# Column tiles of the unit projections split the output columns, and the first gate and up chunk are processed together

## Chip, cores and metric

The kernel runs on all eight cores of one Trainium2 chip. The metric is device time in microseconds of the slowest core, compared by the median of several runs.

## What is computed

One encoder layer over 512 tokens of width 1024, in f32:

```
h = x + 0.5 * SwiGLU_1(RMSNorm(x))
p = RMSNorm(h) @ W_in  ->  q, k, v, f, gate_f, gate_a
y = (sigmoid(gate_f) * (Fourier(f) @ W_fb) + sigmoid(gate_a) * (GQA(q, k, v) @ W_ab)) @ W_out
h = h + y
h = h + CrossAttention(RMSNorm(h), RMSNorm(mem))
h = h + 0.5 * SwiGLU_2(RMSNorm(h))
out = RMSNorm_final(h)
```

SwiGLU is (silu(x W_gate) * (x W_up)) W_down with an inner width of 2816. RMSNorm scales each token's row by the inverse root of the mean of its squares.

## The kernel before, in words

**Split of the work.** Every core computes the first SwiGLU, k, v and f for all 512 tokens, since attention and Fourier transform need them all. From q on, a core computes only for its own 64 tokens: q, both gates, the branch projections, the output, cross attention and the second SwiGLU. Activations lie with features on partitions. Each core reads all the weights, as one stream of 105 chunks of up to 1 MB (128 partitions x 2048 f32), in the order of use.

**Products for all tokens.** These split a weight chunk into a high and a low fp32r part: ScalarE makes `w_hi` (`hi_through`), VectorE makes `w_lo` (`lo_through`, L865), and TensorE does three products per tile (`product`, L354 to L356). The first SwiGLU takes 11 pairs of chunks (gate in `ps_a`, up in `ps_b`), each 48 products per chunk. The row factor of the norm isn't folded into x but applied to the result on VectorE (`gate_t`, `up_t`).

**The head of the kernel.** SyncE issues chunk 0 in quarters, alternating with quarters of x, then chunks 1 and 2. `project_new` runs chunk 0 one k tile after another, as parts of x come in; chunk 1 (up) follows as a whole by `project`, with the matmul that sums the squares over features (`sum_rows`, L1265) in its middle. Of the eight tiles of squares, GpSimd makes and adds four, ScalarE and VectorE the other four.

**Units.** A projection for the 64 own tokens is a unit: activations [128, 64] are stationary and weights stream as plain f32, 512 columns wide, so only 64 output partitions are needed. Even k tiles go to the lower 64 columns of the array and PSUM partitions (LOW), odd k tiles to the upper (HIGH), and the two halves work side by side (`piece`, L1337). Each half holds a partial sum. The result is copied to `unit_sb` [128, 512] (`unit_out`), and `combine` (L1357) adds the halves and turns tokens to columns at once: four matmuls with `pair_ident`, two stacked 64x64 identities, as moving operand. There are 28 units: q0, q1, gf0, gf1, ga0, ga1, yf0, yf1, ya0, ya1, out0, out1, cq, co0, co1, eleven of the second SwiGLU (`ffn2_0` to `ffn2_10`) and down2_0, down2_1. An `ffn2` unit differs: its first chunk is 8 k tiles of 256 gate columns, its second 8 k tiles of 256 up columns, so its matmuls have 256 columns. cq is 256 columns wide and takes two matmuls to combine.

**What sets the order.** Each engine runs its own handwritten order and waits on semaphores. SyncE issues the loads of the stream in order; each waits until the last user of its buffer is done (`chunk_used` of `BEFORE[c]`, L391) or, for buffers that come into being later, on `SLOT_FREE`. Buffers grow from 6 to 19 along the kernel. The load of the second chunk of ya1 (chunk 59) waits for the last piece of f1 on TensorE. The stretch from k to the first attention scores is an exchange among all engines: GpSimd sums the squares of the memory (`mem_sq`, once `mem_early` has landed), then does the rotary steps of k and of q (`head_b`, `head_c`, `kq`); VectorE normalizes k and q (`head_norm`) and makes `w_lo` of f0 and the low parts of k and q; ScalarE makes `k_both` and then `q_hi`; `scores(0)` waits for `q_lo`. In `head_norm(0)` VectorE stops for `take(1)`, which waits for `combine(q1)`.

## Time and profile before

| | us |
|---|---|
| median of 3 runs (lowest, highest) | 616.97 (615.36, 617.08) |
| the profiled execution, its own time | 616.61 |
| span of its slowest core (core 2) | 614.8 |
| spans of the other seven cores | 607.0 to 613.6 |
| TensorE (PE) busy | 584.5 (95%) |
| VectorE (DVE) busy | 255.8 (42%) |
| ScalarE (ACT) busy | 181.1 (29%) |
| GpSimd (POOL) busy | 60.4 (10%) |
| mean granted clock of core 2 | 0.987 |
| read from HBM by core 2 | 105.90 MB, 173 GB/s over the span |

Times in all rows are of core 2, in microseconds from the start of its span. A matmul's record is longer than the distance to the next one, since matmuls are pipelined: 0.39 us records stand 0.23 us apart. One f32 matmul in the source is two records, one fp32r matmul or one transpose is one. PEld is the load of the stationary operand. A row of the timeline gives start, duration, engine, line, operation, result and sources, shapes and count, and in brackets the idle time before it and what ended that.

### The profile page before, as it was taken

The numbers are of one execution on the slowest core, as the hardware profiler recorded it, in microseconds if no ns is written. First come the engines' busy times: TensorE is split into PE (matmuls) and PEld (weight loads), VectorE is DVE, ScalarE is ACT, GpSimd is POOL, SyncE is SP. The second block draws the span as 40 slices with busy tenths as digits, with TensorE's granted clock in tenths as the row PEclk, the third lists the DMA queues.
The fourth block names the chain that finished last, engine by engine and source line by source line (L and its number), as shares of the span: only waits on it lengthen the run. The fifth ranks groups of instructions, "written<-read, shape, count | busy, mean of one in ns | idle before, by whom it ended". The sixth has DMA issues, their size and how long they took to land.

```text
span 614.8 us, 7172 instructions; the slowest of 8 cores (607.0 to 614.8 us)
## 1 busy us (share of the span) xinstructions
PE 584.5 (95%) x3082; PEld 452.9 (74%) x3082; DVE 255.8 (42%) x283; ACT 181.1 (29%) x224; POOL 60.4 (10%) x47
## 2 busy tenths in 40 slices
PE   3899999999999999999999999996999998899996
PEld 2688888888888888888888888575895467766632
DVE  4863535254333224425336534588643223212201
ACT  3642313223112112313115323535534332300010
POOL 4100000000000000000000001098003800000000
PEclk9999999999999999999999999997999998899999
DMA  8951323122333321312113336983819999999993
GB/s 205 322 190 69 136 70 102 52 65 90 102 138 111 113 118 69 138 43 85 44 58 113 138 136 196 323 306 101 286 57 261 291 277 345 340 337 313 330 337 129
DMA packets 17888, 106.63 MB, mean 173 GB/s; under 512 B 2368, under 2 KB 2880, under 8 KB 7360
## 3 DMA queue, kind: packets, MB, share of 16 engines
q1 hardware_dynamic: 16992, 103.39, 51.9%
q10 hardware_dynamic: 864, 2.78, 1.5%
q8 instruction: 24, 0.39, 0.3%
q14 instruction: 8, 0.07, 0.0%
HBM read 105.90 MB, written 0.26 MB: 173 GB/s over the span
## 4 chain that ended last, share of the span: by engine, by line
PE 86%; DMA 6%; DVE 4%; ACT 1%; SPq 1%; issue 1%; DVEq 0%; ACTq 0%
PE ps_b L1337 13%; PE ps_a L354 9%; PE ps_a L356 9%; PE ps_a L355 9%; PE ps_b L354 7%; PE ps_b L356 7%; PE ps_b L355 6%; DMA raw<-stream 6%; PE ps_d L356 4%; PE ps_d L354 4%; PE ps_d L355 4%; PE ps_d L1357 3%; PE ps_c L356 3%; PE ps_c L354 3%; PE ps_c L355 3%; DVE w_lo L860 1%
## 5 line engine op out<-in xcount | busy, mean ns | idle before, releaser
L860 DVE TENSOR_TENSOR w_lo<-raw,w_hi 128x2048 fp32r<-128x2048 f32 (+4 forms) x48 | 92.2, 1930 | 12.7 <-ACT w_hi L529 12.7
L529 ACT ACTIVATE w_hi<-raw 128x2048 fp32r<-128x2048 f32 (+4 forms) x48 | 75.7, 1585 | 52.6 <-PE ps_d L356 24.5
L354 PE MATMUL ps_a<-x_hi,w_hi 128*128 128x512 f32 x192 | 76.3, 397 | 11.3 <-DVE x_lo L877 11.3
L355 PE MATMUL ps_a<-x_lo,w_hi 128*128 128x512 f32 x192 | 75.7, 394 | 0.0
L356 PE MATMUL ps_a<-x_hi,w_lo 128*128 128x512 f32 x192 | 75.5, 393 | 0.0
L354 PE MATMUL ps_b<-x_hi,w_hi 128*128 128x512 f32 x176 | 69.0, 392 | 0.5 <-DVE w_lo L860 0.5
L355 PE MATMUL ps_b<-x_lo,w_hi 128*128 128x512 f32 x176 | 68.5, 389 | 0.0
L356 PE MATMUL ps_b<-x_hi,w_lo 128*128 128x512 f32 x176 | 68.5, 389 | 0.0
L1337 PE MATMUL ps_b<-raw,scaled 128*64 128x256 f32 (+1 forms) x400 | 51.9, 409 | 0.0
L354 PEld LDWEIGHTS ps_a<-x_hi,w_hi 128*128 128x128 f32 x192 | 36.6, 191 | 19.5 <-issue 11.9
L860 DVE TENSOR_TENSOR up_t<-ps_b,row_factor 128x1024 f32<-128x1024 f32 x11 | 13.5, 1225 | 76.5 <-PE ps_b L356 76.5
L355 PEld LDWEIGHTS ps_a<-x_lo,w_hi 128*128 128x128 f32 x192 | 36.6, 191 | 7.9 <-issue 0.2
L356 PEld LDWEIGHTS ps_a<-x_hi,w_lo 128*128 128x128 f32 x192 | 36.6, 191 | 7.7
L1337 PEld LDWEIGHTS ps_b<-raw,scaled 128*64 128x64 f32 x400 | 30.6, 140 | 14.4 <-issue 4.0
L529 ACT ACTIVATE ff_hi<-up_t 128x1024 fp32r<-128x1024 f32 x11 | 11.7, 1063 | 94.0 <-DVE up_t L860 94.0
L354 PEld LDWEIGHTS ps_b<-x_hi,w_hi 128*128 128x128 f32 x176 | 33.0, 188 | 7.9 <-DVE w_lo L860 0.9
L355 PEld LDWEIGHTS ps_b<-x_lo,w_hi 128*128 128x128 f32 x176 | 33.0, 188 | 7.1 <-issue 0.2
L356 PEld LDWEIGHTS ps_b<-x_hi,w_lo 128*128 128x128 f32 x176 | 33.0, 188 | 6.9
L443 POOL COPY h_own<-h 128x512 f32<-128x512 f32 x1 | 1.1, 1064 | 357.0 <-DVE h L971 357.0
L571 ACT ACTIVATE silu_t<-gate_t 128x1024 f32<-128x1024 f32 x11 | 11.7, 1061 | 81.8 <-DVE gate_t L860 81.8
L860 DVE TENSOR_TENSOR gate_t<-ps_a,row_factor 128x1024 f32<-128x1024 f32 x11 | 13.5, 1225 | 52.0 <-PE ps_a L356 51.9
L1357 PEld LDWEIGHTS ps_d<-pair_ident,unit_sb 128*128 128x128 f32 x220 | 27.0, 193 | 10.9 <-issue 8.7
(212 smaller groups left out, 960.7 us busy)
## 6 DMA issues: line engine op xcount, KB each, us to landing
raw<-stream SPq DMA_DIRECT2D x80, 1024.0 KB, 16.9
raw<-stream SPq DMA_DIRECT2D x8, 768.0 KB, 4.9
raw<-stream SPq DMA_DIRECT2D x8, 640.0 KB, 4.2
raw<-stream SPq DMA_DIRECT2D x8, 512.0 KB, 24.5
h<-xT SPq DMA_DIRECT2D x4, 512.0 KB, 10.8
raw<-stream SPq DMA_DIRECT2D x4, 256.0 KB, 9.2
mem_early<-memT ACTq DMA_DIRECT2D x1, 1024.0 KB, 19.9
mem<-memT ACTq DMA_DIRECT2D x1, 1024.0 KB, 10.6
```

The costliest lines, as they stand in the source:

```text
L354: nc.tensor.matmul(out, a[0], b[0], start=start, stop=False)
L355: nc.tensor.matmul(out, a[0], b[1], start=False, stop=False)
L356: return nc.tensor.matmul(out, a[1], b[0], start=False, stop=stop)
L443: nc.gpsimd.tensor_copy(h_own[:, :, :], h[:, :, 0:OWN]).then_inc(S["h_own_kept"], 1)
L529: return nc.scalar.activation(out, in_, ACT.Copy, scale=scale)
L571: nc.scalar.activation(silu_t[:, :, :], gate_t[:, :, :], ACT.Silu).then_inc(S["silu"], 1)
L860: return nc.vector.tensor_tensor(out, a, b, op)
L1337: last = nc.tensor.matmul(unit_bank(u)[(LOW, HIGH)[k % 2], col0:col0 + width], stack[:, k, :], raw[SLOT[c]][:, s], start=k < 2, stop=k >= ...
L1357: last = nc.tensor.matmul(turned_bank(u)[:, i * OWN:(i + 1) * OWN], unit_sb[u % 2][:, i * P:(i + 1) * P], pair_ident[:, :], start=True, st ...
```

## The change

In the diff `_unit` pieces lose their column fields. A unit's k tile is now two matmuls with the same stationary operand: columns 0 to 255 into LOW and 256 to 511 into HIGH (for cq 128 and 128), so that each half holds the finished sum of its columns. `unit_sb` becomes [128, 256], and `combine` is two transposes (one for cq) in place of four (two) matmuls with `pair_ident`, whose load goes. The chunks of an `ffn2` unit become k tiles 0 to 3 and 4 to 7 of gate and up side by side. At the head, quarters of chunk 1 are loaded between those of chunk 0 and x, split in quarters too, and `first_pair_by_k` runs gate and up of each k tile in turn. The second pair uses `ps_c` and `ps_d`, and the summing matmul moves into the middle of its gate chunk. GpSimd's share of the squares goes to ScalarE and VectorE, and the small multiply of `head_gain` moves from the first norm to the second pair.

```diff
def _block(tag, n):
-    _unit(f"{tag}{n}", [(0, 0, 4, 0, BANK, 0), (1, 4, 4, 0, BANK, 0)], [(4, BANK)] * 2, D_TILES)
+    _unit(f"{tag}{n}", [(0, 0, 4), (1, 4, 4)], [(4, BANK)] * 2, D_TILES)
...
 for _j in range(FF_PAIRS):
-    _unit(f"ffn2_{_j}", [(0, 0, D_TILES, 0, COLS, 0), (1, 0, D_TILES, COLS, COLS, 0)], [(D_TILES, COLS)] * 2, D_TILES)
+    _block("ffn2_", _j)
...
-        stat_bank = ps_c[:, 0, :]
+        stat_banks = ps_d[:, 1, :], ps_c[:, 0, :]
         own_stat_bank = ps_c[:, 1, 0:OWN]
         mem_stat_bank = ps_d[:, 1, 0:MEM_LEN]
...
 
         c_score_bank = ps_c[:, 0, :].rearrange("p (t k) -> p t k", k=MEM_LEN)
 
+        def unit_cols(u):
+
+            return (P if kind(u) == "cq" else COLS)
+
         def unit_bank(u):
-            return ps_b[:, u % 2, :]
+            return ps_b[:, u % 2, 0:unit_cols(u)]
 
         def turned_bank(u):
...
         PAIR_OF = {"gf": 0, "ga": 1}
 
 
-        POOL_TILES = range(4)
-        NORM_TILES = [range(len(POOL_TILES), D_TILES), range(D_TILES)]
-        SQUARES = sum(len(tiles) for tiles in NORM_TILES)
-
-        SUM_STEPS = [0, len(NORM_TILES[0]) + 2, len(NORM_TILES[0]) + 2 + 1 + D_TILES]
+        SUM_STEPS = [0, D_TILES + 1, 2 * (D_TILES + 1)]
+
+        def gate_bank(j):
+
+            return ps_c if j == 1 else ps_a
+
+        def up_bank(j):
+            return ps_d if j == 1 else ps_b
 
         block = ctx.enter_context(nc.Block())
...
                 s = slice(QUARTER * p, QUARTER * (p + 1))
                 sp.dma_start(raw[0][:, s], stream[0, :, s]).then_inc(first_loaded[p], 16)
                 sp.dma_start(h[:, 2 * p:2 * p + 2, :], xT[:, 2 * p:2 * p + 2, :]).then_inc(x_loaded[p], 16)
-            load(1)
+                sp.dma_start(raw[1][:, s], stream[1, :, s]).then_inc(second_loaded[p], 16)
             load(2)
+            load(3)
             sp.dma_start(ch_raw[:, :], channel_dft).then_inc(S["tables_loaded"], 16)
             sp.dma_start(dft_raw[:, :, :], position_dft).then_inc(S["tables_loaded"], 16)
             sp.dma_start(ident[:, :], identity).then_inc(S["consts_loaded"], 16)
-            sp.dma_start(pair_ident[:, :], pair_identity).then_inc(S["consts_loaded"], 16)
             sp.dma_start(head_gain[:, 0:2], head_gains).then_inc(S["consts_loaded"], 16)
-            for c in range(3, N_CHUNKS):
+            for c in range(4, N_CHUNKS):
                 load(c)
             sp.wait_ge(S["final_out"], 1)
...
             nc.gpsimd.memset(head_ones[HIGH, HIGH], 1.0).then_inc(S["consts_set"], 1)
 
 
-            pool.wait_ge(S["consts_set"], 4)
-            for n, d in enumerate(POOL_TILES):
-                pool.wait_ge(x_loaded[d // 2], 16)
-                if n >= 1:
-                    pool.wait_ge(S["pool_summed"], n)
-                tt(pool_square[:, :] if n else pool_sum[:, :], h[:, d, :], h[:, d, :], ALU.mult)\
-                    .then_inc(S["pool_squared" if n else "pool_summed"], 1)
-                if n >= 1:
-                    pool.wait_ge(S["pool_squared"], n)
-                    tt(pool_sum[:, :], pool_sum[:, :], pool_square[:, :], ALU.add).then_inc(S["pool_summed"], 1)
-
...
                     act.wait_ge(first_loaded[q], 16)
                     copy(w_hi[0][:, s], raw[0][:, s]).then_inc(first_hi if q < 3 else S["hi_made"], 1)
                 high(d, G_FFN1, (x_loaded[d // 2], 16))
-            made[0] = 1
-            hi_through(1)
-            for d in NORM_TILES[0]:
+                if d % 2 == 0:
+                    act.wait_ge(second_loaded[q], 16)
+                    copy(w_hi[1][:, s], raw[1][:, s]).then_inc(second_hi if q < 3 else S["hi_made"], 1)
+            made[0] = 2
+            for d in range(D_TILES):
                 square(d, 0, (x_loaded[d // 2], 16))
-            hi_through(2)
+                if d == 3:
+                    hi_through(2)
+            hi_through(3)
             act.preload_act_table(ACT.Abs_reciprocal_sqrt)
             root(0)
...
                     dve.wait_ge(*((first_hi, q + 1) if q < 3 else (S["hi_made"], 1)))
                     minus(w_lo[0][:, s], raw[0][:, s], w_hi[0][:, s]).then_inc(first_lo if q < 3 else S["lo_made"], 1)
                 low(d, 0, G_FFN1)
-            made[0] = 1
-            lo_through(1)
-            for d in NORM_TILES[0]:
+                if d % 2 == 0:
+                    dve.wait_ge(*((second_hi, q + 1) if q < 3 else (S["hi_made"], 2)))
+                    minus(w_lo[1][:, s], raw[1][:, s], w_hi[1][:, s]).then_inc(second_lo if q < 3 else S["lo_made"], 1)
+            made[0] = 2
+            for d in range(D_TILES):
                 add_squares(d, 0)
-            dve.wait_ge(S["pool_summed"], len(POOL_TILES))
-            dve.wait_ge(S["n_summed"], SUM_STEPS[1] - 1)
-            tt(square_sum[:, :], square_sum[:, :], pool_sum[:, :], ALU.add).then_inc(S["n_summed"], 1)
-            lo_through(2)
+                if d == 3:
+                    lo_through(2)
+            lo_through(3)
             norm_half(0)
-            dve.wait_ge(S["consts_loaded"], 48)
-            nc.vector.tensor_scalar(head_gain[:, 2:3], head_gain[:, 1:2], SCALE, None, ALU.mult)\
-                .then_inc(S["q_gain_scaled"], 1)
             norm_factor(0)
 
...
                 for j in HALF_PAIRS[half]:
                     c = FIRST[f"gate_up1_{j}"]
                     dve.wait_ge(S["chunk_used"], c + 1)
-                    tt(gate_t[:, :, :], ps_a[:, :, :], rf, ALU.mult).then_inc(S["gate_out"], 1)
+                    tt(gate_t[:, :, :], gate_bank(j)[:, :, :], rf, ALU.mult).then_inc(S["gate_out"], 1)
                     lo_through(c + 2)
                     dve.wait_ge(S["chunk_used"], c + 2)
                     if j >= 1:
                         dve.wait_ge(S["ff_lo"], j)
-                    tt(up_t[:, :, :], ps_b[:, :, :], rf, ALU.mult).then_inc(S["up_out"], 1)
+                    tt(up_t[:, :, :], up_bank(j)[:, :, :], rf, ALU.mult).then_inc(S["up_out"], 1)
                     dve.wait_ge(S["silu"], j + 1)
                     dve.wait_ge(S["up_out"], j + 1)
                     tt(up_t[:, :, :], up_t[:, :, :], silu_t[:, :, :], ALU.mult).then_inc(S["product"], 1)
                     lo_through(c + 3)
                     if j == 1:
+                        dve.wait_ge(S["consts_loaded"], 32)
+                        nc.vector.tensor_scalar(head_gain[:, 2:3], head_gain[:, 1:2], SCALE, None, ALU.mult)\
+                            .then_inc(S["q_gain_scaled"], 1)
                         dve.wait_ge(S["tables_hi"], 2)
...
 
-            def project_new(out, c, n):
+            def first_pair_by_k():
 
                 for k in range(D_TILES):
-                    pe.wait_ge(*((first_lo, k // 2 + 1) if c == 0 and k < 6 else lo_ready(c)))
-                    pe.wait_ge(S["n_lo"], D_TILES * n + k + 1)
+                    pe.wait_ge(*((first_lo, k // 2 + 1) if k < 6 else lo_ready(0)))
+                    pe.wait_ge(S["n_lo"], k + 1)
+                    for m in range(2):
+                        last = product(ps_a[:, m, :], weight(0, k, m), x_part(k), k == 0, k == D_TILES - 1)
+                    if k == D_TILES - 1:
+                        last.then_inc(S["chunk_used"], 1)
+                    pe.wait_ge(*((second_lo, k // 2 + 1) if k < 6 else lo_ready(1)))
+                    for m in range(2):
+                        last = product(ps_b[:, m, :], weight(1, k, m), x_part(k), k == 0, k == D_TILES - 1)
+                    if k == D_TILES - 1:
+                        last.then_inc(S["chunk_used"], 1)
+
+            def project_new(out, c):
+
+                pe.wait_ge(*lo_ready(c))
+                for k in range(D_TILES):
+                    pe.wait_ge(S["n_lo"], D_TILES + k + 1)
                     for m in range(2):
                         last = product(out[:, m, :], weight(c, k, m), x_part(k), k == 0, k == D_TILES - 1)
                     if k == D_TILES - 1:
                         last.then_inc(S["chunk_used"], 1)
-                    if n == 1 and k == 5:
+                    if k == 5:
                         sum_rows(1)
 
...
                     if j == 0:
-                        project_new(ps_a, c, 0)
-                        project(ps_b, c + 1, lambda: sum_rows(0))
+                        first_pair_by_k()
+                    elif j == 1:
+                        project(ps_c, c, lambda: sum_rows(0))
+                        project(ps_d, c + 1, lambda: pe.wait_ge(S["n_neg_half"], 1))
                     else:
-                        pe.wait_ge(S["gate_out"], j)
+                        pe.wait_ge(S["gate_out"], j - (j == 2))
                         project(ps_a, c)
-                        pe.wait_ge(S["up_out"], j)
+                        pe.wait_ge(S["up_out"], j - (j == 2))
                         project(ps_b, c + 1)
+                if half == 0:
+                    pe.wait_ge(S["up_out"], 2)
                 for p in range(DOWN_PAIRS):
                     out = (ps_c, ps_d)[p % 2]
...
             def piece(u, i, ready=()):
 
                 _, pieces, k_tiles = UNITS[u]
                 stack = UNIT_STACK[kind(u)]
-                c, k0, nk, col0, width, before = pieces[i]
+                c, k0, nk = pieces[i]
+                cols = unit_cols(u)
+                skipped = sum(n for other, _, n in pieces[:i] if other == c)
                 if i == 0 and u >= 2:
                     pe.wait_ge(S["unit_out"], u - 1)
-                pe.wait_ge(raw_loaded[SLOT[c]], 16 * (USE[c] - (SLOT[c] == 0)))
+                pe.wait_ge(raw_loaded[SLOT[c]], 16 * (USE[c] - (SLOT[c] < 2)))
                 for k in range(k0, k0 + nk):
                     for semaphore, value, at_k in ready:
-                        if k == at_k and col0 == 0:
+                        if k == at_k:
                             pe.wait_ge(S[semaphore], value)
-                    s = slice((before + k - k0) * width, (before + k - k0 + 1) * width)
-                    last = nc.tensor.matmul(unit_bank(u)[(LOW, HIGH)[k % 2], col0:col0 + width], stack[:, k, :],
-                                            raw[SLOT[c]][:, s], start=k < 2, stop=k >= k_tiles - 2)
+                    for half, rows in enumerate((LOW, HIGH)):
+                        first = (2 * (skipped + k - k0) + half) * cols
+                        last = nc.tensor.matmul(unit_bank(u)[rows, :], stack[:, k, :], raw[SLOT[c]][:, first:first + cols],
+                                                start=k == 0, stop=k == k_tiles - 1)
                 if i == len(pieces) - 1 or pieces[i + 1][0] != c:
                     last.then_inc(S["chunk_used"], 1)
...
                     pe.wait_ge(*taken_at(u - 1))
-                for i in range(2 if kind(u) == "cq" else 4):
-                    last = nc.tensor.matmul(turned_bank(u)[:, i * OWN:(i + 1) * OWN],
-                                            unit_sb[u % 2][:, i * P:(i + 1) * P], pair_ident[:, :],
-                                            start=True, stop=True)
+                n = unit_cols(u) // P
+                turned = turned_bank(u)[:, 0:2 * n * OWN].rearrange("p (h i t) -> p h i t", i=n, t=OWN)
+                for i in range(n):
+                    last = nc.tensor.transpose(turned[:, :, i, :], unit_sb[u % 2][:, i * P:(i + 1) * P], ident[:, :])
                 last.then_inc(S["turned"], 1)
 
             U = UNIT
             pe.wait_ge(S["up_out"], FF_PAIRS)
...
                *column_chunks(a["w_cv"][0]), *column_chunks(a["w_co"][0], BANK),
-               *gate_up(a["w2_gate"][0], a["w2_up"][0], range(FF_PAIRS)),
+               *blocks(np.stack([a[f"w2_{n}"][0].reshape(D_MODEL, FF_PAIRS, COLS) for n in ("gate", "up")], axis=2)
+                       .reshape(D_MODEL, 2 * D_FF)),
```

## Rows read from the trace of the kernel before

**Rows 1.** The page, part 4: shares of the chain that ended last, by engine.
```profile
PE 86%; DMA 6%; DVE 4%; ACT 1%; SPq 1%; issue 1%; DVEq 0%; ACTq 0%
```

**Rows 2.** Busy time by stretch: stretch, length, engines, then clock, DMA share, GB/s.
```profile
37.00:375.00 338.00, 338.00 (x1493) 279.98 (x1492) 139.74 (x110) 90.22 (x74) 0.00 (x0) 1.00 0.29 97
445.00:460.00 15.00, 15.00 (x124) 14.69 (x123) 6.27 (x13) 5.32 (x14) 0.00 (x0) 1.00 0.19 76
460.00:605.00 145.00, 137.99 (x960) 87.58 (x959) 32.29 (x71) 33.58 (x65) 18.50 (x15) 0.98 0.98 312
510.00:515.00 5.00, 2.31 (x14) 1.85 (x11) 2.90 (x5) 1.91 (x3) 0.00 (x0) 0.80 1.01 342
590.00:595.00 5.00, 3.55 (x18) 1.12 (x16) 0.00 (x0) 0.60 (x1) 0.00 (x0) 1.00 0.99 334
```

**Rows 3.** The chain of waits at its end: start, duration, what.
```profile
579.62 25.70 DMA raw<-stream
...
605.36 1.08 PE ps_b L1337 x4
606.44 1.03 PE ps_c L1551 x8
607.48 0.91 PE ps_d L1357 x8
```

**Rows 4.** SyncE's waits from 450 to 462 us: in total, times, longest.
```profile
SPq L397 <- PE ps_a L356: 18.6, 1, 18.6
```

**Rows 5.** Timeline of SyncE's queue around the end of that wait.
```profile
459.55 1.28 SPq L397 DMA_DIRECT2D raw<-stream  x3
```

**Rows 6.** Timeline of the first pair, TensorE and VectorE.
```profile
8.75 2.39 DVE L877 SCALAR_TENSOR_TENSOR x_lo<-h,gain,x_hi 128x512 fp32r<-128x512 f32 x2 [0.89 <-ACT x_hi L529]
...
17.45 0.39 PE L356 MATMUL ps_a<-x_hi,w_lo 128*128 128x512 f32 x1
19.25 0.47 PE L354 MATMUL ps_a<-x_hi,w_hi 128*128 128x512 f32 x1 [1.42 <-DVE x_lo L877]
...
20.30 1.40 DVE L877 SCALAR_TENSOR_TENSOR x_lo<-h,gain,x_hi 128x512 fp32r<-128x512 f32 x2
...
24.59 0.39 PE L356 MATMUL ps_a<-x_hi,w_lo 128*128 128x512 f32 x1
25.43 0.50 PE L354 MATMUL ps_b<-x_hi,w_hi 128*128 128x512 f32 x1 [0.46 <-DVE w_lo L860]
```

**Rows 7.** Groups of instructions: VectorE's step on a finished gate chunk.
```profile
L860 DVE TENSOR_TENSOR gate_t<-ps_a,row_factor 128x1024 f32<-128x1024 f32 x11 | 13.5, 1225 | 52.0 <-PE ps_a L356 51.9
```

**Rows 8.** The chain of waits: units, combines (L1357) and transposes (L1460).
```profile
436.13 0.87 PE ps_c L1460 x8
437.00 3.58 PE ps_b L1337 x16
...
446.84 0.84 PE ps_d L1357 x8
...
537.47 1.04 PE ps_d L1357 x8
538.51 3.60 PE ps_b L1337 x32
```

**Rows 9.** Timeline of VectorE, from k to the first scores.
```profile
401.23 0.42 DVE L1004 COPY kq<-ps_d 128x256 f32<-128x256 f32 x1 [2.20 <-PE ps_d L1357]
...
426.79 2.16 DVE L860 TENSOR_TENSOR q_lo<-kq,q_hi 64x512 fp32r<-64x512 f32 x2 [0.67 <-ACT q_hi L529]
```

**Rows 10.** Timeline of GpSimd, same stretch.
```profile
398.14 4.36 POOL L421 TENSOR_TENSOR mem_sq<-mem_early 128x2048 f32<-128x2048 f32 x1 [18.77 <-DMA mem_early<-memT]
...
414.06 2.67 POOL L421 TENSOR_TENSOR kq<-head_c,head_b 128x1024 f32<-128x1024 f32 x1
417.36 1.27 POOL L421 TENSOR_TENSOR head_b<-head_a,rope_cos 128x512 f32<-128x512 f32 x1 [0.63 <-DVE head_a L995]
```

**Rows 11.** Timeline of ScalarE, same stretch.
```profile
424.16 2.60 ACT L529 ACTIVATE q_hi<-kq 64x512 fp32r<-64x512 f32 x4 [2.45 <-POOL kq L421]
```

More of the change, by code:

```diff
@@ L98 @@
 for _n in range(2):
-    _unit(f"yf{_n}", [(0, 0, GROUPS, 0, BANK, 0)], [(GROUPS, BANK)], GROUPS)
+    _unit(f"yf{_n}", [(0, 0, GROUPS)], [(GROUPS, BANK)], GROUPS)
 _wide("ya")
@@ L105 @@
 for _n in range(2):
-    UNITS.append((f"out{_n}", [(_first + 2 * _h + _n, 4 * _h, 4, 0, BANK, 0) for _h in range(2)], D_TILES))
+    UNITS.append((f"out{_n}", [(_first + 2 * _h + _n, 4 * _h, 4) for _h in range(2)], D_TILES))
 _chunks("ck1", (D_TILES, P))
-_unit("cq", [(0, 0, 4, 0, COLS, 0), (0, 4, 4, 0, COLS, 4)], [(D_TILES, COLS)], D_TILES)
+_unit("cq", [(0, 0, 4), (0, 4, 4)], [(D_TILES, COLS)], D_TILES)
 _chunks("cv", (D_TILES, COLS))
 for _n in range(2):
-    _unit(f"co{_n}", [(0, 0, 2, 0, BANK, 0)], [(2, BANK)], 2)
+    _unit(f"co{_n}", [(0, 0, 2)], [(2, BANK)], 2)
 for _j in range(FF_PAIRS):
-    _unit(f"ffn2_{_j}", [(0, 0, D_TILES, 0, COLS, 0), (1, 0, D_TILES, COLS, COLS, 0)], [(D_TILES, COLS)] * 2, D_TILES)
+    _block("ffn2_", _j)
 DOWN2_SPLIT = [[4, 4, 4, 4, 4, 2], [4, 4, 4, 4, 2, 2, 2]]
 for _n in range(2):
-    _unit(f"down2_{_n}", [(_i, sum(DOWN2_SPLIT[_n][:_i]), _k, 0, BANK, 0) for _i, _k in enumerate(DOWN2_SPLIT[_n])],
+    _unit(f"down2_{_n}", [(_i, sum(DOWN2_SPLIT[_n][:_i]), _k) for _i, _k in enumerate(DOWN2_SPLIT[_n])],
           [(_k, BANK) for _k in DOWN2_SPLIT[_n]], FF_TILES)
@@ L189, in encoder_block @@
         h_own = at("h_own", [P, D_TILES, OWN], SM + 9)
-        unit_sb = [at(f"unit_sb{b}", [P, BANK], SM + 11 + 2 * b) for b in range(2)]
+        unit_sb = [at(f"unit_sb{b}", [P, COLS], SM + 11 + b) for b in range(2)]
         T = SM + 15
@@ L293, in encoder_block @@
         first_loaded = [sem(f"first_loaded{i}") for i in range(4)]
-        first_hi, first_lo = sem("first_hi"), sem("first_lo")
+        second_loaded = [sem(f"second_loaded{i}") for i in range(4)]
+        first_hi, first_lo, second_hi, second_lo = (sem(n) for n in ("first_hi", "first_lo", "second_hi", "second_lo"))
         S = {n: sem(n) for n in (
@@ L629, in unit_out @@
                     scale = 1.0
-                copy(unit_sb[u % 2][:, 0:cols], unit_bank(u)[:, 0:cols], scale).then_inc(S["unit_out"], 1)
+                copy(unit_sb[u % 2][:, 0:unit_cols(u)], unit_bank(u), scale).then_inc(S["unit_out"], 1)
             def v_high(tt_):
@@ L1264, in sum_rows @@
                 pe.wait_ge(S["n_summed"], SUM_STEPS[n + 1])
-                nc.tensor.matmul(stat_bank, ones[:, :], square_sum[:, :], start=True, stop=True).then_inc(S["n_stat"], 1)
+                nc.tensor.matmul(stat_banks[n], ones[:, :], square_sum[:, :], start=True, stop=True).then_inc(S["n_stat"], 1)
             def project(out, c, between=None):
@@ L1321, in _ @@
             pe.wait_ge(S["gate_out"], FF_PAIRS)
-            project_new(ps_a, FIRST["k"], 1)
+            project_new(ps_a, FIRST["k"])
             def piece(u, i, ready=()):
@@ L1363, in _ @@
             pe.wait_ge(S["up_out"], FF_PAIRS)
[L1364 removed]
+            pe.wait_ge(S["consts_loaded"], 32)
             unit(U["q0"], [("x_own_made", 1, 0)])
@@ L1709 @@
     nc = _bacc.Bacc("TRN2", target_bir_lowering=False, num_devices=CORES)
-    order = ["xT", "memT", "stream", "gains", "head_gains", "rope", "channel_dft", "position_dft", "identity",
-             "pair_identity"]
+    order = ["xT", "memT", "stream", "gains", "head_gains", "rope", "channel_dft", "position_dft", "identity"]
     args = [nc.dram_tensor(name, in_maps[0][name].shape, F32, kind="ExternalInput").ap() for name in order]
```

26 lines of the change are left out of this document (9 added, 17 removed).

## The prediction

> **What bounds the kernel now.** The chain of waits comes first: 86% of it is TensorE and 6% is one item of DMA [rows 1]. Busy time by stretch says where. From 37 to 375 us TensorE is busy 338.00 of 338.00 us and the DMA engines 0.29: TensorE is the bound, so what the head saves moves everything behind it. From 460 to 605 us the DMA share is 0.98 at 312 GB/s; in the 15 us ahead of that it is 0.19 [rows 2]. The chain's last item of DMA is a load issued at 579.6 that lands 25.7 us later [rows 3], so it isn't late in its issue, it stands in a backlog. 312 GB/s for 145 us is 45.2 MB: all that is left of the weights. The transfers therefore set the end, and they start when SyncE gets on: it had stood 18.6 us before the load of chunk 59, for TensorE's last piece of f1 [rows 4], and issues three loads from 459.55 [rows 5]. So the span is: time to the end of f1 (459.5), a fixed 145.8 us of transfers, and 9.5 us from 605.3 to 614.8. A saving counts if it lies before f1's end or after the last landing; between them it is covered by the transfers. If that cover were gone, the TensorE savings named below under the third rival would be worth some 15 us.
>
> I sum against the profiled execution (616.6, span 614.8); the median of the three runs, 617.0, lies 0.4 above, and I put the same difference on it.
>
> **The head.** Before, TensorE stands twice in the first pair. Matmuls that follow each other start 0.23 us apart; from 17.45 to 19.25 it waits for the third quarter of x and chunk 0, 1.57 over the 0.23, and from 24.59 to 25.43 for the low part of chunk 1, 0.61 over [rows 6]. Together 2.2. With gate and up of each k tile in turn, a quarter of the loads gives 24 products (5.5 us at full clock) instead of 12, while a quarter is now 1 MB, at the head's some 300 GB/s 3.5 us. After the first quarter TensorE no longer waits. Beside that GpSimd's squares go. VectorE's two `x_lo` took 2.39 beside them and 1.40 without [rows 6]; half of that 1.0 lies before the first product, which runs at the low rate anyway: I take 0.2. The summing matmul is only moved. Head: -2.4, bounds -1.6 (a quarter of chunk 1 lands late, 0.8) and -2.9 (0.5 at the start, and a little of the slow products). What is new: ScalarE waits for the quarter of chunk 1 with the next `x_hi` behind it; at the first k tiles the products of one k tile still stand 0.42 apart, so 12 take 5 us and hide it. SyncE issues two DMAs more, ahead of loads that nobody needs before 40 us: nothing. ScalarE makes four more squares and VectorE three more additions (some 0.7 each), during the second half of the pair: nothing.
>
> The statistic is now summed at half of chunk 2, some 5.5 us behind the first pair (about 40 us). VectorE then owes the norm, three Newton steps, two multiplies, the low part of ff, `gate_t(1)` and the low part of chunk 4; five of these are 1.2 us each [rows 7], with ScalarE's silu and high part between them about 13 us. TensorE meanwhile has 72 products, 16.4 us, and then needs chunk 4. 3 us of slack: nothing. The wait that stands before the upper half of chunk 3 was met 10 us earlier. Chunks 0 and 1 come free together and about 9 us later for chunk 0; its next load is used after 75 us: nothing. Banks `ps_a`, `ps_b` of pair 2 wait for the outputs of pair 0, 10 us earlier.
>
> **The units.** Sixteen records of 512 columns take 3.58, the 32 of 256 columns of an `ffn2` unit 3.60 today [rows 8]: the new form costs +0.02. Only cq's 128 columns have no row; between 1.8 (no change) and 3.6 (each as slow as 256 columns), covered by the transfers. Copies to `unit_sb` are half as wide, never last.
>
> **The combines.** Eight records take 0.84 to 1.04; eight transposes 0.87, so two take 0.22 [rows 8]. Saved 0.62, or up to 0.8 behind a unit, in each of 27, and about 0.3 in cq. Before f1's end there are four, q0, q1, gf0, gf1. gf1's stands between TensorE work with no gap: -0.62. The first three lie ahead of `scores(0)`, which waits for `q_lo`, done at 428.95 [rows 9], and what leads to `q_lo` is this: `mem_early` lands at 398.1, GpSimd sums squares, does the three rotary steps of k (to 416.73), those of q [rows 10]; ScalarE's `q_hi` follows GpSimd [rows 11], `q_lo` follows that. q0 and q1 save 1.25 in front of `take(1)`, for which VectorE had waited until 401.23 [rows 9], but GpSimd goes from the sums to the rotary steps with no gap and isn't earlier for it. Only a gap of 0.63 before q's steps, ended by VectorE [rows 10], could close.
>
> GpSimd's steps of k take 2.67 where q's half-size step takes 1.27 [rows 10]; the two engines get in each other's way, as in the head. If VectorE comes 1.25 sooner, it may win a whole step (-2.6), or put its 2.3 us `w_lo` of f0 in front of a GpSimd step and delay k, behind which ScalarE's `k_both` and `q_hi` stand in order (+2.4). I take 0, since the row nearest to `q_lo`, `q_hi` behind GpSimd, doesn't depend on VectorE's place, and keep both ends.
> The Trainium skill, SBUF — State Buffer, section "SBUF: two separate sides", calls this port an exclusive lock held for the whole instruction; by that rule a half-gain can't be, and the sum would be one step more or less than without it.
>
> **The sum.** Head -2.4, gf1 -0.62, units +0.02, contention 0: f1 ends at 456.5 instead of 459.5. The transfers shift as a whole. After the last landing: the last piece of down2_1, the statistic, then the combine, 0.91 [rows 3], becomes 0.22: -0.69. Together -3.7: the span 611.1, the median 613.3, 0.6% less. (Some 0.3%, 1.9 us, is what a measurement of this kernel can tell from no change.)
>
> **Rivals.**
> 1. The contention gives a whole step: -2.6 more, -6.3, 610.7. For it: GpSimd waited 0.63 for VectorE, and VectorE's early work would leave GpSimd alone. Against: `mem_early` lands when it lands. 0.22.
> 2. The transfers eat the head's gain: the interleaved quarters land late or VectorE's `w_lo` steps delay k (+2.4), and only -1.3 is left: 615.7, no change to be told. For it: chunk 1's quarters now stand before x's. Against: the slack above. 0.14.
> 3. The end becomes TensorE's. Between 460 and 605 it is busy 137.99 of 145 us [rows 2], and 22 combines of 0.65 and cq save 15 us; were the transfers not the bound, the span would be some 18 us shorter, 599. Against: DMA share 0.98 throughout and the 25.7 us backlog. 0.03.
> The Trainium skill, HBM Reference, section "Specifications (TRN2)", gives each core of a pair about 358 GB/s; at that rate the 45.2 MB would be over in 126 us and this rival would hold, by an estimate of that page. The trace shows 312, and that decides.
> 4. Slower: TensorE, faster than the transfers, stands in the second SwiGLU and its clock is low at the end. A unit's two chunks take 2.1 MB at 0.33 MB per us, 6.3 us, in which TensorE has 3.60 + 0.25 us of work, 61%. At 2.31 busy of 5 us the granted clock was 0.80 (low for part of it), at 3.55 of 5 it was 1.00 [rows 2]; 3.05 lies between. If it is at half over the last landings, the 3.2 us behind the landing (1.08, 1.03 [rows 3], the later statistic of the same size) double, and the last 7 us of products before it come some 5 us late: +8 - 3.7 = +4.5, 621.5. [...] 0.05.
>
> The forecast has 0.56. Its own range is 611.5 to 615.0 (head -1.6 to -2.9, contention up to 1.2 either way). To hold 8 in 10 it reaches to the first two rivals: 610.2 to 615.9. Faster by over 0.3% (below 615.1): forecast, rivals 1 and 3, 0.81; same: 0.13, rival 2 nearly whole; slower 0.06.
>
> **What would show it.** Head: no gap in TensorE's row between the first product and 34 us, chunk 2 begun at about 34, the product of chunk 4 without a wait near 56.5. Combines: two transposes, 0.2 to 0.4 in all. Mixer: `scores(0)` 2.4 earlier, and GpSimd's rotary steps in the same lengths; there rival 1 shows as shorter ones. SyncE: the long wait ends near 456.5, then a DMA share near 1 to about 601.6, with idle time on TensorE in the second SwiGLU, ended by DMA, that wasn't there. Behind the last landing 8.8 us. I'm wrong if DMA share falls below 0.9 in that stretch (then TensorE set the end), if f1's end moves by less than 1.5 or more than 5, or if a low clock stands in the last 20 us.

## The result and the profile after

| | before | after |
|---|---|---|
| median | 617.03 (4 runs) | 610.4 (4 runs, 608.86 to 611.67) |
| ratio to before | | 0.9902 (0.9884 to 0.992) |
| the same kernel, measured once more with later runs | | 0.9904 (0.9889 to 0.9919) |
| profiled execution, own time and span | 616.61, 614.8 | 611.67, 609.6 |
| TensorE busy | 584.5 | 569.4 |

0.9902 of 617.0 is -6.0 us (-4.9 to -7.2). The forecast was 613.3 (-3.7). For the experiments the ratio stands and not the median: some executions of most kernels, the one before among them, have TensorE's clock lowered on a pair of cores or more for other reasons and last 20 us or more longer, and the ratios leave those out.

The slowest core of the profiled execution is now core 5:

```profile
core 2: 606.9 us, clock 0.985
...
core 5: 609.6 us, clock 0.979
```

In its chain of waits (page, part 4) TensorE's share has fallen and that of DMA has grown; before they were 86 and 6% [rows 1]:

```profile
PE 82%; DMA 11%; DVE 4%; ACT 1%; issue 1%; DVEq 0%; SPq 0%; ACTq 0%
```

Busy time by stretch, columns as in [rows 2]:

```profile
37.00:375.00 338.00, 338.00 (x1491) 279.50 (x1490) 144.29 (x118) 91.61 (x77) 1.06 (x1) 1.00 0.30 98
445.00:456.00 11.00, 11.00 (x92) 10.78 (x91) 5.62 (x13) 3.80 (x10) 0.00 (x0) 1.00 0.01 2
456.00:600.00 144.00, 127.10 (x1045) 87.47 (x1045) 30.32 (x71) 31.49 (x65) 18.61 (x15) 0.95 0.96 314
590.00:595.00 5.00, 5.00 (x30) 2.63 (x28) 0.85 (x2) 0.42 (x1) 0.00 (x0) 0.63 0.99 280
```

The shape is that of before: TensorE without a gap from 37 to 375, an idle stretch of the DMA engines ahead of f1's end, then full transfers to the end. But TensorE is busy 127.1 of 144 us there, where it was 138.0 of 145. SyncE's one long wait in front of chunk 59, now and in [rows 4]:

```profile
SPq L402 <- PE ps_a L358: 17.9, 1, 17.9
```

TensorE's waits for DMA behind f1's end (total, times, longest), first after, core 5, then before, core 2:

```profile
PE ps_b L1354 <- DMA raw<-stream: 9.4, 7, 2.9
```

```profile
PE ps_b L1337 <- DMA raw<-stream: 2.0, 2, 1.5
```

What the shorter combines save comes back as waiting for weights. On the eight cores of after these waits are 7.7 to 13.7 us.

One core's time mixes the change with where that core stood. So here are the milestones, each the mean over the eight cores of one profiled execution, read from each core's timeline in us: end of the issue of v's chunk (the first SwiGLU is then all but over), landing of `mem_early`, GpSimd's first rotary step, first scores, end of f1 on TensorE, last landing of weights, end of the span; and the largest span.

```
                        v     mem   rotary scores  f1 end  landing  end    slowest core
before                374.7  396.2  407.1  427.7   458.0   601.0   611.3   614.8
after                 372.1  392.7  403.8  424.2   453.9   598.1   607.0   609.6
after, second time    372.2  392.6  403.8  424.2   453.9   594.6   603.5   608.7
head only             372.2  392.2  403.5  424.2   454.5   597.2   607.2   613.1
units only            375.2  397.1  407.9  428.3   458.0   599.9   608.8   612.8
memory load on SyncE  373.9  378.6  401.0  421.9   452.1   594.3   603.3   607.3
ga0, ga1 ahead of f1  372.5  393.2  404.3  424.7   462.0   593.5   602.4   605.2
both                  373.1  377.9  400.2  421.0   458.5   589.1   598.0   599.9
```

Up to f1's end two executions of the changed kernel agree within 0.1; the last landing differs by 3.5. So the first six columns can be read to some tenths, the last three only to 2 or 3 us, and the ratios decide on time.

The head, core 5 of after: the first two products, then where chunk 2 begins. From 10.32 to 33.67 TensorE has no gap; the two of [rows 6] are gone. On six of eight cores there is none over 0.8. On cores 0 and 4, which had begun at 7.8 us, there is one of 1.7 in front of chunk 2; the last row is core 0's.

```profile
10.32 0.77 PE L356 MATMUL ps_a<-x_hi,w_hi 128*128 128x512 f32 x1 [10.32 <-DVE x_lo L872]
10.89 0.63 PE L357 MATMUL ps_a<-x_lo,w_hi 128*128 128x512 f32 x1
...
33.44 0.39 PE L358 MATMUL ps_b<-x_hi,w_lo 128*128 128x512 f32 x1
33.67 0.39 PE L356 MATMUL ps_c<-x_hi,w_hi 128*128 128x512 f32 x1
```

```profile
33.14 0.50 PE L356 MATMUL ps_c<-x_hi,w_hi 128*128 128x512 f32 x1 [1.71 <-DVE w_lo L855]
```

GpSimd from the landing of the memory to q, core 2 of after, the same core as [rows 10]. The lengths of the rotary steps and the gap of 0.63 are those of before; only all of it is 2.4 to 2.5 earlier (the sums take 10.8 in all, 10.7 before, though divided differently):

```profile
395.64 3.60 POOL L426 TENSOR_TENSOR mem_sq<-mem_early 128x2048 f32<-128x2048 f32 x1 [18.39 <-DMA mem_early<-memT]
...
406.43 2.39 POOL L426 TENSOR_TENSOR head_b<-head_a,rope_cos 128x1024 f32<-128x1024 f32 x1
408.78 2.81 POOL L426 TENSOR_TENSOR head_c<-head_c,rope_sin 128x1024 f32<-128x1024 f32 x1
411.66 2.66 POOL L426 TENSOR_TENSOR kq<-head_c,head_b 128x1024 f32<-128x1024 f32 x1
414.96 1.27 POOL L426 TENSOR_TENSOR head_b<-head_a,rope_cos 128x512 f32<-128x512 f32 x1 [0.63 <-DVE head_a L990]
```

The chain of waits on core 5: gf1's combine behind transposes, a unit of the second SwiGLU with its combine, and the end. A combine is 0.22 in the flow of transposes and 0.37 behind a unit (0.84 and 1.04 in [rows 8]); a unit of 32 records of 256 columns takes the 3.60 that was expected.

```profile
443.25 0.87 PE ps_c L1477 x8
444.12 0.22 PE ps_d L1376 x2
...
529.28 3.60 PE ps_b L1354 x32
532.89 0.37 PE ps_d L1376 x2
...
571.87 28.84 DMA raw<-stream
600.70 0.04 issue
600.75 1.08 PE ps_b L1354 x8
601.83 1.03 PE ps_c L1568 x8
602.86 0.24 PE ps_d L1376 x2
```

### The profile page after: what moved, and what is told of

The parts are those of the page before. It is cut to its first block, busy times and chain, and to the rows that moved or that the text cites. A ratio compares the mean times of both kernels' runs of the same rounds, so it can differ in the third digit from the quotient of the medians.

```text
span 609.6 us, 7421 instructions; the slowest of 8 cores (601.9 to 609.6 us)
## 1 busy us (share of the span) xinstructions
PE 569.4 (93%) x3205; PEld 453.9 (74%) x3205; DVE 252.2 (41%) x289; ACT 180.1 (30%) x231; POOL 51.0 (8%) x40
## 4 chain that ended last, share of the span: by engine, by line
PE 82%; DMA 11%; DVE 4%; ACT 1%; issue 1%; DVEq 0%; SPq 0%; ACTq 0%
DMA raw<-stream 10%; PE ps_a L356 9%; PE ps_a L358 9%; PE ps_a L357 9%; PE ps_b L1354 9%; PE ps_b L356 6%; PE ps_b L357 6%; PE ps_b L358 6%; PE ps_d L357 4%; PE ps_d L358 4%; PE ps_d L356 4%; PE ps_c L357 4%; PE ps_c L358 4%; PE ps_c L356 4%; DMA h<-xT 1%; DVE head_b L986 1%
## 5 line engine op out<-in xcount | busy, mean ns | idle before, releaser
L356 PE MATMUL ps_a<-x_hi,w_hi 128*128 128x512 f32 x176 | 69.5, 395 | 10.3 <-DVE x_lo L872 10.3
L357 PE MATMUL ps_a<-x_lo,w_hi 128*128 128x512 f32 x176 | 69.0, 392 | 0.0
L358 PE MATMUL ps_a<-x_hi,w_lo 128*128 128x512 f32 x176 | 69.0, 392 | 0.0
L356 PE MATMUL ps_b<-x_hi,w_hi 128*128 128x512 f32 x160 | 62.5, 390 | 0.0
L357 PE MATMUL ps_b<-x_lo,w_hi 128*128 128x512 f32 x160 | 62.3, 389 | 0.0
L358 PE MATMUL ps_b<-x_hi,w_lo 128*128 128x512 f32 x160 | 62.2, 389 | 0.0
L356 PE MATMUL ps_a<-w_hi,x_hi 128*128 128x256 f32 x96 | 29.1, 303 | 7.5 <-DVE w_lo L855 7.5
L356 PE MATMUL ps_c<-ff_hi,w_hi 128*128 128x512 f32 x88 | 34.2, 389 | 0.0
L357 PE MATMUL ps_c<-ff_lo,w_hi 128*128 128x512 f32 x88 | 34.2, 389 | 0.0
L358 PE MATMUL ps_c<-ff_hi,w_lo 128*128 128x512 f32 x88 | 34.2, 389 | 0.0
```

The source lines that it names most:

```text
L356: nc.tensor.matmul(out, a[0], b[0], start=start, stop=False)
L357: nc.tensor.matmul(out, a[0], b[1], start=False, stop=False)
L358: return nc.tensor.matmul(out, a[1], b[0], start=False, stop=stop)
```

## The experiments

**1. The head alone.** The kernel before, with all of the diff but the units, the combine and `pair_ident`:

```diff
-                        project_new(ps_a, c, 0)
-                        project(ps_b, c + 1, lambda: sum_rows(0))
+                        first_pair_by_k()
+                    elif j == 1:
+                        project(ps_c, c, lambda: sum_rows(0))
```

> The kernel before with only the head of the change: chunk 1 loaded in quarters, gate and up of each k tile in turn, statistic in the second pair, no squares on GpSimd; units and combines as before. Theory (transfers behind f1's end are a fixed block, so an earlier f1 moves the end by as much): f1's end 2.5 us earlier than before on the mean of the cores, no gain behind the last landing, time -2.5 us (-0.4%). Rival (the head lets the memory load land earlier too, so the mixer gains more than the head did): f1's end 3.5 or more earlier, time -3.5. Rival (TensorE sets the end): also -2.5, but the DMA share between 480 and 590 us would be under 0.95.

Ratio 0.995 (0.9929 to 0.9972): -3.1 us. f1's end is 3.5 earlier (458.0 to 454.5), not 2.5. The first SwiGLU gives 2.5 of it; the other 1.0 appears between v's chunk and the landing of the memory (21.5 us before, 20.0 here), and everything behind follows. That is the sign of the expectation's first rival; f1's end decides for it, the ratio (-1.7 to -4.4 us) can't. In this execution five cores, the slowest among them, end 9.8 to 10.9 behind their last landing and not 9.5, and no core waits more than 2.0 us for weights behind f1: with the old combines and an earlier f1, TensorE is last on them.

**2. The units alone.** The kernel before with the column split and the two transposes:

```diff
-                                            unit_sb[u % 2][:, i * P:(i + 1) * P], pair_ident[:, :],
...
+                    last = nc.tensor.transpose(turned[:, :, i, :], unit_sb[u % 2][:, i * P:(i + 1) * P], ident[:, :])
```

> The kernel before with only the column split of the units and the two transposes; head as before. Theory: of 27 combines that get 0.65 us shorter, only gf1's (before f1's end) and the last (after the last landing) count: time -1.3 us (-0.2%), scores(0) where it was, f1's end 0.6 earlier, 0.7 less behind the last landing. Rival (TensorE sets the end): -15 us. Rival (TensorE, faster than the transfers, drops its clock at the end and loses the gain): 0 or above.

Ratio 0.9975 (0.9957 to 0.9992): -1.5 us, as expected. The head of this execution came 0.5 late (v at 375.2), and f1's end at 458.0: 0.5 gained between them. The 22 combines behind f1 bring nothing to be seen; TensorE's waits for DMA there are 7.0 to 11.1 us on the eight cores. The two parts' ratios multiply to 0.9925; the whole is 0.9902, and the intervals meet. That the whole is the larger gain would fit the rows of experiment 1, where TensorE held back a part of the head's gain until its combines were shorter, but these runs can't tell it from noise.

**3. Where the hidden gain is.** In the kernel before and in the changed one, 26 of the last 35 loads transfer only their first half (12.6 MB left out; the second halves of those weights are stale, so the output isn't the reference's):

```diff
+                if c >= FIRST["ffn2_0"] and BEFORE[c] in OF_UNITS and chunk_cols(BEFORE[c]) >= cols:
+                    cols //= 2
```

> The kernel before; of 26 of the last 35 loads (second SwiGLU) only the first half is transferred, 12.6 MB left out, so the output isn't the reference's; the instructions of all engines are the same. Theory (before, the transfers set the end, but TensorE was only just behind them: busy 138 of 145 us): without those bytes TensorE sets the end, some 2 us of DMA-ended idle time go: -0 to -4 us against before. Rival (the transfers have more room than that): -10 or more.

> The changed kernel with the same 12.6 MB left out. Theory (the 22 shorter combines behind f1's end are worth some 14 us on TensorE and are hidden by the transfers): without those bytes they show: -11 to -14 us against the changed kernel, -13 to -17 against the kernel before with the same loads cut; idle time of TensorE ended by DMA between 560 and 600 us gone. Rival (shorter combines are no gain on TensorE, since the next product waits for what they feed): about -4 against the kernel before with the same loads cut.

> The kernel before with 12.6 MB of the loads of the second SwiGLU left out, once more (its output isn't the reference's): -0 to -4 us against before, which the undisturbed cores of the first run showed (607.9 to 612.6 against 607.0 to 614.8). Rival (the transfers have more room): -10 or more.

The kernel before hardly moves. There is no ratio for it, since a single execution of it can be compared: 614.4, with spans of 607.7 to 612.6, where five of before beside it took 614.89 to 617.37. In its first measurement six cores had 607.9 to 612.6 as well, and two 632. With 12% less to load it is thus some 0.5 to 3 us faster. The changed kernel without the same bytes is at 0.9682 (0.9654 to 0.971) of before: -19.6 us, and -13.6 against the changed kernel; 17 to 19 against the kernel before with the same cut (597.4 to 614.4 in time, 591.7 to 610.4 in the cores' mean end), where 13 to 17 were expected. Of TensorE's waits behind f1, the 9.4 us for DMA are gone; what leads the list is the wait that was second (core 6):

```profile
PE ps_a L356 <- DVE w_lo L857: 2.7, 1, 2.7
PE ps_c L1573 <- ACT own_sq L778: 1.3, 1, 1.3
```

So the combines are worth at least what was summed for them on TensorE, and the transfers hide it. It also shows how near before was to the other bound: in its profiled execution cores 0, 3 and 5 never wait for weights behind f1, and core 3 ends 14.4 us behind its last landing, not 9.5. There TensorE was last, on the slowest core the transfers.

**4. What sets the mixer.** In the changed kernel SyncE issues the early memory load ahead of v's chunk:

```diff
-            act.dma_start(mem_early[:, :, :], memT).then_inc(S["mem_early_loaded"], 16)
...
             for c in range(4, N_CHUNKS):
+                if c == FIRST["v"]:
+                    sp.wait_ge(S["chunk_used"], FIRST["k"])
+                    sp.dma_start(mem_early[:, :, :], memT).then_inc(S["mem_early_loaded"], 16)
                 load(c)
```

> The changed kernel with the early memory load (1 MB) issued by SyncE ahead of the chunk of v, instead of by ScalarE behind the rotary tables, where it shares the DMA engines with 4 MB of weights. Theory (GpSimd's sums over the memory, behind that load, set when the rotary steps begin, and q_lo follows them): the load lands near 380 instead of 393, the sums are over near 391, VectorE's two norm steps of 3.3 us each, which now run beside them, take 1.2 each, GpSimd's first rotary step starts 4 to 6 us earlier, scores(0) and f1's end with it, and the time goes down by 4 to 6 us against the changed kernel (-10 to -12 against the kernel before). Rival (VectorE's own chain sets the rotary steps): rotary steps at most 1 us earlier, time within 1 us of the changed kernel. Rival (TensorE or the units' loads, now 3 us later, set it): a new wait of TensorE for a chunk of gf0 or for w_lo of f0, no gain.

The load lands at 378.6 instead of 392.7, the sums are over at 387.8 instead of 403.5, yet the first rotary step is only 2.7 earlier and f1's end 1.8, where 4 to 6 were expected for both. The ratio, 0.9893 (0.9869 to 0.9917), can't be told from the changed kernel's; the mean last landing (594.3) lies at the lower of that kernel's two (598.1, 594.6). The reason stands in the timeline of core 5. VectorE, and GpSimd's sums beside it:

```profile
380.79 0.69 DVE L887 TENSOR_SCALAR neg_half<-ps_c 128x512 f32<-128x512 f32 x1 [5.39 <-PE ps_c L1262]
382.24 0.85 DVE L857 TENSOR_TENSOR newton<-rsq 128x512 f32<-128x512 f32 x1 [0.77 <-ACT rsq L539]
383.13 2.73 DVE L857 TENSOR_TENSOR newton<-newton,neg_half 128x512 f32<-128x512 f32 x1
385.90 1.64 DVE L896 SCALAR_TENSOR_TENSOR row_factor<-newton,rsq 128x512 f32<-128x512 f32 x1
...
399.11 1.29 DVE L992 SCALAR_TENSOR_TENSOR head_a<-kq,head_gain,head_b 128x1024 f32<-128x1024 f32 x1
```

```profile
378.95 3.60 POOL L429 TENSOR_TENSOR mem_sq<-mem_early 128x2048 f32<-128x2048 f32 x1 [2.65 <-DMA mem_early<-memT]
382.63 5.50 POOL L429 TENSOR_TENSOR mem_sq<-mem_sq 128x1024 f32<-128x1024 f32 x3
400.54 2.40 POOL L429 TENSOR_TENSOR head_b<-head_a,rope_cos 128x1024 f32<-128x1024 f32 x1 [12.42 <-DVE head_a L992]
```

The norm step on `head_a` takes 1.29 alone; in the changed kernel on this core, beside the sums, 3.31. That is the gain. But a Newton step now lasts 2.73 and the row factor 1.64, 0.69 each otherwise: the two engines' clash has moved, and k comes 3 us later. The three additions on GpSimd end at 385.31, 386.99 and 388.12, and VectorE's two long instructions at 385.86 and 387.53, each 0.55 behind one of them, while the instruction that reads PSUM (0.69 beside GpSimd's first one) isn't held.
The Trainium skill, SBUF — State Buffer, section "SBUF: two separate sides", calls the port between these two engines a lock that one instruction holds to its end; the trace agrees, with 2.73 for a step of 0.69.

**5. Filling the idle stretch of the DMA engines.** In the changed kernel ga0 and ga1 come ahead of f1, in the stream and on TensorE, so that four more loads find a free buffer before f1 ends:

```diff
-for _n in range(2):
-    _block("gf", _n)
-    _chunks(f"f{_n}", (D_TILES, COLS))
-_wide("ga")
+_block("gf", 0)
+_chunks("f0", (D_TILES, COLS))
+_block("gf", 1)
+_wide("ga")
+_chunks("f1", (D_TILES, COLS))
...
             values(0)
+            unit(U["ga0"])
...
             combine(U["gf1"])
+            unit(U["ga1"])
```

> The changed kernel with the units ga0 and ga1 before f1 in the stream and on TensorE (ga0 behind values(0), ga1 behind combine(gf1)); four loads, 3.67 MB, then wait for them instead of for f1, so they fall into the stretch of 15 us in which the DMA engines are idle. f1's end comes 7.3 us later. Theory (the block of transfers sets the end, at 0.31 to 0.33 MB per us): 3.67 MB are 11.3 us less behind f1's end, which comes 7.3 later: time -4 us against the changed kernel (-10 against before), longest wait of SyncE near f1 under 10 us. Rival (TensorE sets the end): no change against the changed kernel, or slower by what ga1 covered before in front of the Fourier steps (0 to +3).

Ratio 0.986 (0.984 to 0.9879): -8.6 us, 2.6 less than the changed kernel, though f1's end is 8.1 us later. The DMA share from 445 to 457, which was 0.01, and that of the later transfers, on core 2:

```profile
445.00:457.00 12.00, 12.00 (x100) 10.21 (x100) 2.09 (x5) 1.92 (x4) 0.00 (x0) 1.00 0.86 317
480.00:590.00 110.00, 99.13 (x861) 68.70 (x857) 23.64 (x58) 22.28 (x45) 13.03 (x12) 0.98 1.00 331
```

The idle stretch is shorter, not gone: SyncE still waits 10.4 us for f1's last piece on this core, where under 10 was expected, and the DMA share from 460 to 465 is 0.00. A milestone of TensorE goes back by 8 us and the kernel gets faster: the bytes left to load behind f1 decide, not f1 itself. The size is 2.6, or 4.6 by the mean landing against one execution of the changed kernel and 1.1 against the other, where 4 was expected; its sign is sure, its size to 2 us.

**6. Both.** 

> The changed kernel with both edits of the runs before: the early memory load on SyncE ahead of v, and ga0, ga1 ahead of f1. Each alone moved the last landing 3.8 and 4.6 us forward on the mean of the cores. Theory (both shift the same block of transfers, one by an earlier mixer, one by filling its idle stretch): they add, last landing 8 us before the changed kernel's, time -6 to -8 us against it, ratio to before 0.978 to 0.982. Rival (TensorE becomes the bound when the transfers end 8 us sooner): TensorE's DMA-ended idle time in the second SwiGLU, 11 us now, is all that is there to take; so up to 8 no sign of it, but a gain under 5 would say so.

Ratio 0.9795 (0.9754 to 0.9836), and 0.9794 (0.977 to 0.9819) when measured again:

> The kernel with both edits (e7) once more, on the chip of e9 for the comparison: ratio to before 0.9795 again, between 0.976 and 0.983.

The changed kernel was measured again beside the first of these two (0.9904):

> The changed kernel once more, on the chip of these runs, for the comparison with the run that has both edits: ratio to before 0.990 as in its first measurement (-6 us), of which my sum explains 3.7 on the profiled core and 4.3 on the mean of the cores; between 0.988 and 0.992.

So both edits give -6.7 us against the changed kernel, as expected, and more than any kernel so far: 603.3 against 610.4 and 617.0. The memory load, which alone couldn't be told, shows here: the load of chunk 59 ends its issue at 437.4 on the mean of the cores instead of 440.9, the last landing comes at 589.1 instead of 593.5. In this execution the cores lie closer together, 595.5 to 599.9, than in the changed kernel's (601.9 to 609.6), but in the second one they lie at 592.4 to 601.0, so a narrower spread isn't shown.

**7. The clash taken away.** Both edits, and GpSimd waits for k before it sums:

```diff
             pool.wait_ge(S["mem_early_loaded"], 16)
+            pool.wait_ge(S["k_out"], 1)
```

> The kernel with both edits (e7), and GpSimd waits for VectorE's finished k before it sums the squares of the memory. In e7 the sums, now from 378 to 387, ran beside VectorE's Newton step and row factor, which took 2.73 and 1.64 instead of 0.69 each, so k came 3 us late: the price of the two engines in each other's way had moved, not gone. Theory: these take 0.69 each again, GpSimd's first rotary step starts 2 to 3 us earlier than in e7 (400.2 on the mean of the cores), f1's end and the last landing with it, time -2 to -3 against e7. Rival (the sums, now beside the statistics of k and q, slow VectorE's steps there by as much): within 1 us of e7.

The steps take 0.69 each again and `kq` begins at 384.28, 3.3 earlier than in the run of experiment 4. But in the mean over the cores the rotary step begins at 399.7, where the kernel with both edits has 400.2, and the ratio is 0.9785 (0.9761 to 0.9809): no difference. The chain of waits of core 5 says why. TensorE goes from the statistic (379.74) through q0 and q1 to the combine at 393.23 without a stop, and VectorE takes q0 at 393.63 (394.32 in experiment 4), so 0.7 of the 3.3 is all that passes on:

```profile
383.37 3.60 PE ps_b L1358 x32
386.97 0.59 PE ps_c L1389 x4
387.56 1.88 PE ps_b L1358 x16
389.44 1.91 PE ps_c L1396 x4
391.35 1.88 PE ps_b L1358 x16
393.23 0.37 PE ps_d L1380 x2
```

The mechanism (the clash delays k) held; what it was taken to cost didn't, since the next work waits for TensorE.

## Why the prediction was right or wrong

The sign and the bound held: faster, inside the stated range, though by 6.0 us and not 3.7. By its steps:

- **The transfers set the end, a saving counts before f1's end or after the last landing.** Held for the slowest core, shown by experiments 3 and 5. "A fixed 145.8 us" was too strict: as mean over the cores the block took 142.6 before and 143.8 and 140.3 in two executions of the changed kernel. That scatter of 2 us or so is as large as most terms of the sum. On core 2, for which the sum was made, f1's end came to the tenth as forecast (456.5), but the block then took 141.2 where it had taken 145.4, and the last landing stands at 598.0 instead of 601.6. And TensorE was last on core 3 before, and on five cores with the head alone, so the bound was nearer to changing than "0.03" for rival 3 says.
- **Head -2.4 (-1.6 to -2.9).** 2.6 on the mean of the cores (374.7 to 372.1), 2.1 on core 2 up to the chunk of v. The sign "no gap until 34" missed on two cores of eight, which started 2 us early and waited 1.7 for `w_lo` of chunk 2: the chunk landed there at 27.1 and 27.3 (22.5 to 25.9 on the others), and ScalarE, with squares ahead of it, began its high part at 28.85. The sum had called the four squares and the two extra issues free; on these two cores they weren't.
- **gf1's combine -0.62, units +0.02.** Held: 0.84 became 0.22, a unit takes 3.60. From the first scores to f1's end it is 30.3 before and 29.7 after.
- **Contention 0, scores 2.4 earlier.** Exact on core 2 (429.21 to 426.83), and GpSimd's steps have the same lengths. The row that it read as the price of contention was none: 2.67 is a full-size step and 1.27 a half-size one, and a full-size step took 2.40 in experiment 4. The price stands in q's half-size steps, 3.32 before (core 2) in place of some 1.3, and in VectorE's 3.3 for a step of 1.29:

```profile
418.58 3.32 POOL L421 TENSOR_TENSOR head_c<-head_c,rope_sin 128x512 f32<-128x512 f32 x1
```

  On the mean of the cores scores came 3.5 earlier. **This is the step that failed**: "`mem_early` lands when it lands" was taken as a fixed distance behind the head, and it had been right to watch that load, but it lands 3.5 us earlier, not 2.4 to 2.6. The distance from v's chunk to it was 21.5 before and 21.9 with the units alone; with the new head it is 20.0, 20.6, 20.4 and 20.7 in four executions. The rows show what is behind it: ScalarE issues this load among SyncE's of v, gf0 (two) and f0, of 1 MB each. On every core of before and of two more executions with the old head (the units alone, the second with less to load) it comes behind all four; with the new head it is issued ahead of f0's on 24 of the 40 cores of five executions, and on each of these it lands ahead of f0's too, 19.3 us behind v's issue in the mean, where it is 21.9 on the other 16. Core 2 of after is one of those where the order stayed, and so shows no miss. Before (core 2) SyncE's fourth issue ends at 378.19 and then comes the memory's; after (core 4) the memory's ends at 374.01 and SyncE's fourth at 374.42:

```profile
374.83 3.36 SPq L397 DMA_DIRECT2D raw<-stream  x4
378.19 0.55 ACTq L593 DMA_DIRECT2D mem_early<-memT  x1
```

```profile
371.77 2.65 SPq L402 DMA_DIRECT2D raw<-stream  x4
373.44 0.57 ACTq L589 DMA_DIRECT2D mem_early<-memT  x1
```

  f1's end therefore moved by 4.1, not 3.0. A small part, 0.2 in the mean, is gf0's combine, which the sum had put at nothing: on cores 0, 4 and 7 of before the scores came 0.65 to 1.09 us behind `q_lo`, held by TensorE's own order, and after on no core more than 0.41.
- **The last combine -0.69.** Held: 0.91 became 0.24. Behind the last landing 9.5 became 8.9 on most cores, and 8.8 was forecast. In the mean over the cores it went from 10.3 to 8.9, since TensorE was last on core 3 before; that core wasn't the slowest.
- **The sum.** With the load's 1.1: -4.8 and the scatter, against -6.0 (-4.9 to -7.2) by the ratio. What is left, 0.1 to 2.4, I can't lay to one cause. The forecast's own range of 611.5 to 615.0 is also a little narrower than its terms, which give 611.6 to 615.3. The slowest core before was among four whose memory load landed late, at 397.8 or after; after, the latest is 395.6, which points to a narrower spread of the cores, but one profiled execution each doesn't show it.
- **Rival 1 (-6.3, GpSimd wins a whole step)** names nearly the measured time and is refuted: no step is shorter. The right time for a wrong reason would have been read out of this profile, had its sign not been written down.
- **Rival 2** didn't come; VectorE's order delays nothing on core 2.
- **Rival 3 (TensorE's end, 599)** is refuted for the kernel as it is, and its sum was right for a kernel with less to load: span 18 us shorter was forecast, the mean end is 591.7 against 610.4 with the loads cut in both.
The Trainium skill, HBM Reference, section "Specifications (TRN2)", has 358 GB/s for each core of a pair, from which that rival would hold; by the trace 314 GB/s stand from 456 to 600 us, and 331 in the best stretch of 110 us here, so the measurement decides.
- **Rival 4 (low clock at the end).** Its mechanism came and its price didn't. TensorE, busy 4.47 of the 10 us from 580, has a granted clock of 0.63 from 590 to 595 on core 5, and such a stretch of the lower level (1.2 GHz) stands between 580 and 594 on five of eight cores. One of the signs that the prediction named for being wrong, a low clock in the last 20 us, is thus there: on core 5 the lower level stands from 586.9 to 593.7, and the span ends at 609.6. It used up slack: the last piece begins 0.05 behind the last landing, and all eight cores end 8.8 to 9.1 behind it.

## What to carry to other kernels

Ask of every term where its stretch's bound is: here 15 us of saved TensorE time were hidden by transfers, while 2.5 us at the head and 0.6 ahead of the piece that a load waits for moved the end of that piece, and the transfers with it. When transfers set the end, look for the stretch in which they stand idle and what buffer they wait for: moving work that frees buffers ahead of f1 gave 2.6 us, though f1 itself ended 8.1 later. A term that says "this load lands where it lands" needs a row of its own: a load in a crowd of others moves with the crowd's order, and the eight cores side by side show it where one core doesn't.

## What the runs showed of the hardware

The unexpected part is the memory load: 1 MB issued by ScalarE, beside four loads of 1 MB that SyncE issues, takes 18.7 us from the end of its issue to its landing, mean of the eight cores (19.2 with the units alone), and with the new head 17.5 to 18.1, though nothing near it was changed. On all 64 cores of eight executions it lands behind exactly as many of SyncE's four loads as were issued ahead of it, four with the old head, three or four with the new one: among these loads the order of issue over both engines is the order of landing. In three kernels with the new head SyncE's next issues behind v's, of gf0's two chunks, end 0.75 to 0.98 and 1.35 to 1.95 us behind it, where they ended 0.48 and 0.95 behind it, and this is what lets ScalarE's issue in ahead of the fourth. Why the new head makes SyncE's issues slower there stays open. Issued alone by SyncE ahead of them, the same load takes 5.7 us.
